# A streaming-encoder layer on one core: pairs of attention heads per visit, the last scatter on the fall-through branch, parameter vectors by one transpose

## The chip, the cores and the metric

The kernel runs on one core of a Trainium2 chip. The metric is device time in microseconds (us) of one execution, lower is better. Below, TensorE (PE in the profile) does the matmuls, VectorE is DVE, ScalarE is ACT, GpSimd is POOL and SyncE is SP; SP, ACT and POOL also issue DMA transfers.

## The reference

One layer over 256 tokens of width 2048, float32:

```
xn = rmsnorm(x, norm_mix);  p = xn @ w_in                  # 2048 x 6400, four mixers read parts of p
yA = RWKV-7 mixer (8 heads of 64; a recurrence over tokens, lora terms w2, a2, g2, vectors mu, w0, a0, k_k, k_a, r_k)
yB = chunked band attention (8 heads of 64, relative bias)
yC = differential attention (4 heads, two maps each, T5 bias, rms norm per head)
yD = b * short_conv3(c * h)
x += concat(yA, yB, yC, yD) @ w_out
x += MoE(rmsnorm(x, norm_ffn))    # router: best of 4 groups, then 2 of its 8 experts; 32 experts, hidden 256
out = rmsnorm(x, norm_final)
```

## The kernel before, in words

Every engine has its own instruction list, written out by hand, and they meet at semaphores. Matmuls with large weights are exact to float32 by splitting: ACT copies a weight block to a rounded type (`split_hi`, line 629 of the profile), DVE makes the rest (`split_lo`, L1574), and TensorE multiplies high by high, high by low and low by high.

**The granule.** A granule is a quarter of a 256-column block of `w_in` (or half a block's share of `w_out`): one `split_hi`, one `split_lo` and 24 matmuls of 256 columns (`in_granule`, L972). There are 100 of `w_in` and 32 of `w_out`, numbered in order, and TensorE runs them as `granules(k)` between the small matmuls of the mixers, so that those have something to hide behind. I call a stop between granules for mixer work a visit. ACT's `advance(k)` and DVE's `split_lo(k)` are written into their lists at matching places, at most a few granules ahead.

**The start.** SP loads `x` in two DMAs (rows 0 to 127, rows 128 to 255; L343), then the first blocks of `w_in` (L373). ACT issues the identity and `norm_mix` (L573, L574); POOL issues `mu` and 17 other parameter loads, six of them read with one 4-byte element per partition (`cols(...)`, L484 and L490). ACT squares the first half of `x` (L576), POOL takes the power and scales the identity (`diag0`); TensorE multiplies x by that diagonal, which transposes and normalises (`x_transpose`, L933, banks b = 0 to 7, token halves m = 0 and 1). TensorE runs filler matmuls (`warm`, L922) while it waits. ACT (`x_high`, L590) and DVE (`x_low`, L1562) take the banks out into the halves xTr; then granules 0 to 7 run.

**The mixers.** `bon`, then natural-order transposes of three tensors with a granule after each (L917), four Gram visits with a granule after each (L1068, L1076), the inversion, the scan. Attention: for heads i = 0 to 7 (B) the order on TensorE is `scores(i+1)`, granule, `transpose_probs(i)`, granule, `values(i)`; `scores` contracts over 64 rows (64x128 tile, L1187 and L1188), rows 0 to 63 for even heads and 64 to 127 for odd ones; `values` writes 64 output partitions (128x64 tile, L1224 to L1226). C heads have two maps in one `scores`, one on rows 0 to 63 and one on rows 64 to 127, and full-size `values`.

**The router.** After the output projection, DVE computes the logits' ranks in small instructions; `keys` (L1947) waits for TensorE's ranks, `select` (L1936) builds the gather matrix and TensorE gathers (L1341).

**The experts.** Eight quads (2 of each group) of `gate_up` (L1371) and `down` (L1393, last one L1412), with weights in ten slots that SP refills as TensorE frees them. After the last quad there is `pe.If(more)` around code that runs only if a group got too many tokens (L1506); then, for both cases, the last scatter (L1351, L1352). DVE adds the scattered rows 128 to 255 to the residual, read and written in a permuted layout (`add_scattered`, L1992). ACT squares both halves (L899, L902), POOL multiplies by the gain (`x2z`, L559) and takes the powers (L479), DVE scales rows 0 to 127 (L2070), ACT rows 128 to 255 (L907), and SP stores the output in four DMAs (L450).

Of the kernel before, what the change touches and what calls it, by code (L numbers as in the profile page):

```python
# [79 lines left out]
def build(nc, A, out):  # L80
# [3 lines left out]
    with ctx:  # L84
# [32 lines left out]
        xs, xsq, gain1, diag = at(112, NM, DM), at(128, NM, DM), at(144, KT), at(144.25, NM, P)  # L117
        gain_nat = at(145.5, P)[0:KT, :]
# [34 lines left out]
        yg2, sq_dump, x2n, gain3 = at_r("yg2", 160, 2, 2, 512), at(144, 512), at(112, NM, DM), at(176, DM)  # L153
        x2z = at(128, DM)
# [20 lines left out]
        mu, omu = sb("mu", [P, 14]), sb("omu", [P, 14])  # L175
        w0h, a0h = sb("w0h", [P, AT]), sb("a0h", [P, AT])
        k_k, k_a, ok_a, r_k = sb("k_k", [P, AT]), sb("k_a", [P, AT]), sb("ok_a", [P, AT]), sb("r_k", [P, AT])
# [6 lines left out]
        cw = sb("cw", [P, 3, AT])  # L184
# [35 lines left out]
        def x_bank(b):  # L220
# [8 lines left out]
        x_ld = [sem(f"x_ld{m}") for m in range(NM)]  # L229
# [17 lines left out]
            wo_ev sq_done x2p_done x2o_done tx_ps txa_ev txb_ev lgm_ps rw_scaled gate_half logit_dif exp_done z_done h_half  # L247
# [67 lines left out]

        def backwards(t):

            return t.rearrange("p (m t) -> p m t", m=NM)[:, :, ::-1]
# [22 lines left out]
        def _(sp):  # L341
            for m in range(NM):
                sp.dma_start(xs[:, m, :], x_v[m]).then_inc(x_ld[m], 16)  # L343
# [86 lines left out]
            with sp.If(more):  # L430
                for n in ("low_used", "high_used"):
                    sp.wait_ge(s[n], NGR * NU_GROUP // 2 + CREDIT)
                for nb in range(4):
                    sp.wait_ge(x2_st[nb], 16)
                sp.dma_start(x2o_nat, x2_cols).then_inc(x2o_ld, 16)
# [10 lines left out]
            for m in range(NM):  # L446
                for half in range(2):
                    sp.wait_ge(s[("go", "sq3_done")[m]], 2 * half + (2, 10)[m])
                    part = slice(half * 1024, (half + 1) * 1024)
                    sp.dma_start(out_v[m][:, part], x2n[:, m, part]).then_inc(out_st, 16)  # L450
            sp.wait_ge(out_st, 32 * NM)


        NPAR = 17
# [3 lines left out]
        def _(pool):  # L458
# [4 lines left out]
                (w0h[:, :], cols(A["rwkv_w0"])), (a0h[:, :], cols(A["rwkv_a0"])),  # L463
                (k_k[:, :], cols(A["rwkv_k_k"])), (k_a[:, :], cols(A["rwkv_k_a"])),
                (r_k[:, :], A["rwkv_r_k"].rearrange("l (t e) k -> (e k) (l t)", e=2)),
# [90 lines left out]
            for n in range(4):  # L556
# [3 lines left out]
                if n == 1:  # L560
                    rsqrt(st[:, 0:1])
# [973 lines left out]
        def _(v):  # L1535
# [291 lines left out]
            for i in range(NCH):  # L1827
# [3 lines left out]
                if i >= 1:  # L1831
                    out_low_c(i - 1)
# [265 lines left out]
```

## Time and profile before

| | us |
|---|---|
| median of 3 runs (lowest, highest) | 975.29 (975.19, 976.81) |
| the profiled execution, its own time | 975.61 |
| its span, first to last instruction | 973.8 |
| TensorE busy | 951.4 of the span (98%) |
| DVE, ACT, POOL busy | 437.8 (45%), 282.2 (29%), 79.9 (8%) |
| mean granted TensorE clock | 0.995 |

Read it so: TensorE is busy nearly all the time, so the time changes only where TensorE waits, where its work itself gets shorter, or before its first and after its last real matmul. Times are us from the start of the span. The DMA engines move 425 to 429 GB/s from about 580 us to 935 us.

### The profile page before, as it was taken

Reading aid. Unit: us, or ns where it says so; the run is one execution under the profiler, and the core shown is the slowest. Engines: PE = TensorE matmul, PEld = TensorE weight load, DVE = VectorE, ACT = ScalarE, POOL = GpSimd, SP = SyncE. Lnnn points to the kernel's source line nnn. Section 1 sums busy time; section 2 is a strip of 40 time slices with the busy share of each in tenths; the row PEclk is TensorE's granted clock in tenths of the full one; section 3 lists DMA queues with packets and bytes.
Section 4 is the critical chain, followed back from the end, with each engine's and each line's share of the span. In section 5 each row is a group of like instructions: output and inputs, shape, how many; then the busy total and the mean of one; then the engine's idle time right before and its main releaser. Section 6 shows DMA issues by size and latency. Waiting matters only on the chain.

```text
span 973.8 us, 18328 instructions
## 1 busy us (share of the span) xinstructions
PE 951.4 (98%) x8110; PEld 741.2 (76%) x8110; DVE 437.8 (45%) x693; ACT 282.2 (29%) x458; POOL 79.9 (8%) x87
## 2 busy tenths in 40 slices
PE   8999999999999999999999999999999999999994
PEld 8999999999999999988877656565665656566551
DVE  5657947443656567675443132231414232241404
ACT  6455543232236566545530010100100010010104
POOL 6010003132000000520000000000000000000002
PEclk9999999999999999999999999999999999999998
DMA  9795543233344444699988999999999999999993
GB/s 287 204 286 164 160 129 126 86 94 123 108 125 140 141 138 132 238 306 403 337 336 351 412 395 428 428 427 427 427 427 426 429 427 424 428 428 426 427 404 136
DMA packets 83122, 285.83 MB, mean 294 GB/s; under 512 B 3868, under 2 KB 55288, under 8 KB 69728
## 3 DMA queue, kind: packets, MB, share of 16 engines
q1 hardware_dynamic: 80896, 279.98, 74.4%
q0 software_dynamic: 1824, 4.04, 1.7%
q8 instruction: 66, 1.08, 0.5%
q10 hardware_dynamic: 320, 0.60, 0.2%
q14 instruction: 16, 0.13, 0.0%
HBM read 280.39 MB, written 4.22 MB: 292 GB/s over the span
## 4 chain that ended last, share of the span: by engine, by line
PE 82%; DMA 6%; DVE 5%; ACT 3%; issue 2%; SPq 1%; POOL 0%; DVEq 0%; ACTq 0%; POOLq 0%
PE bank L972 22%; PE bank L1371 22%; PE bank L1393 9%; PE bank L1341 5%; DMA arena<-in_expert_w_gate 4%; PE bank L989 3%; PE bank L991 3%; PE bank L990 3%; DMA arena<-in_w_in 2%; PE bank L917 2%; DVE ring_r L1574 2%; PE bank L1351 1%; PE bank L1412 1%; PE bank L1352 1%; PE bank L1091 1%
## 5 line engine op out<-in xcount | busy, mean ns | idle before, releaser
L972 PE MATMUL bank<-xTr,hi 128*128 128x256 f32 x1344 | 249.1, 287 | 2.1 <-DVE ring_r L1574 2.0
L1371 PE MATMUL bank<-arena 128*64 128x256 f32 x2048 | 229.4, 380 | 0.7 <-DMA arena<-in_expert_w_gate 0.5
L1574 DVE TENSOR_TENSOR ring_r<-arena,hi 128x1024 fp32r<-128x1024 f32 x132 | 163.6, 1251 | 132.6 <-ACT hi L629 130.8
L972 PEld LDWEIGHTS bank<-xTr,hi 128*128 128x128 f32 x1344 | 208.8, 191 | 8.7 <-issue 4.5
L1371 PEld LDWEIGHTS bank<-arena 128*64 128x64 f32 x2048 | 146.0, 137 | 78.4 <-issue 10.8
L972 PE MATMUL bank<-xTr,ring_r 128*128 128x256 f32 x672 | 189.9, 283 | 0.0
L629 ACT ACTIVATE hi<-arena 128x1024 fp32r<-128x1024 f32 x132 | 138.6, 1060 | 112.0 <-PE bank L972 77.4
L972 PEld LDWEIGHTS bank<-xTr,ring_r 128*128 128x128 f32 x672 | 128.6, 191 | 0.0
L1393 PE MATMUL bank<-arena,const 128*64 128x512 f32 x448 | 100.8, 597 | 0.0
L1992 DVE TENSOR_TENSOR arena<-arena,bank 128x512 f32<-128x512 f32 x60 | 63.9, 1111 | 40.5 <-PE bank L1352 40.5
L1393 PEld LDWEIGHTS bank<-arena,const 128*64 128x64 f32 x448 | 30.3, 137 | 54.5 <-issue 52.0
L1341 PEld LDWEIGHTS bank<-Sel,arena 128*128 128x128 f32 x512 | 59.0, 192 | 9.9 <-issue 8.8
L1341 PE MATMUL bank<-Sel,arena 128*128 128x128 f32 x512 | 62.5, 278 | 0.7 <-DVE keys L1947 0.7
L1943 DVE TENSOR_TENSOR arena<-bank,gain_pt 128x512 f32<-128x512 f32 x32 | 22.1, 692 | 89.3 <-PE bank L1341 89.3
L849 ACT ACTIVATE g<-bank,coef 128x256 f32<-128x256 f32 x16 | 7.6, 473 | 155.9 <-PE bank L1371 155.9
L989 PE MATMUL bank<-hi,yTr 128*128 128x512 f32 x128 | 50.4, 394 | 0.0
L2003 DVE SCALAR_TENSOR_TENSOR lora<-g,bank 128x256 f32<-128x256 f32 x16 | 6.7, 422 | 96.5 <-ACT g L849 96.5
L991 PE MATMUL bank<-ring_r,yTr 128*128 128x512 f32 x128 | 49.9, 390 | 0.0
L990 PE MATMUL bank<-hi,yTr 128*128 128x512 f32 x128 | 49.8, 389 | 0.0
L571 ACT ACTIVATE arena<-bank 128x512 f32<-128x512 f32 (+3 forms) x53 | 29.9, 564 | 65.3 <-PE bank L1091 40.4
L1996 DVE TENSOR_TENSOR yg<-bank,yg 128x512 fp32r<-128x512 f32 x32 | 21.0, 676 | 60.8 <-ACT yg L841 60.8
L972 PE MATMUL bank<-hi,xTr 128*128 128x256 f32 x256 | 48.2, 289 | 0.0
(331 smaller groups left out, 945.6 us busy)
## 6 DMA issues: line engine op xcount, KB each, us to landing
arena<-in_expert_w_up SPq DMA_DIRECT2D x30, 2048.0 KB, 22.5
arena<-in_expert_w_gate SPq DMA_DIRECT2D x29, 2048.0 KB, 24.3
arena<-in_w_in SPq DMA_DIRECT2D x50, 1024.0 KB, 5.3
arena<-in_expert_w_down SPq DMA_DIRECT2D x24, 2048.0 KB, 22.9
arena<-in_w_out SPq DMA_DIRECT2D x16, 1024.0 KB, 8.0
arena<-in_expert_w_down SPq DMA_DIRECT2D x14, 1024.0 KB, 13.1
arena<-in_expert_w_gate SPq DMA_DIRECT2D x6, 1024.0 KB, 7.7
arena<-in_expert_w_up SPq DMA_DIRECT2D x4, 1024.0 KB, 8.8
```

The lines of the kernel that those rows point to most:

```text
L571: step(A_(dst, src, ACT.Copy, **kw), signal)
L629: A_(hi[:, g % NHI, :], ring[:, n % 2, q, :], ACT.Copy).then_inc(s["hi_done"], 1)
L972: ins = MM(PJ[n % 2][:, h * U:(h + 1) * U], a, b, start=h + q + tt + k == 0, stop=h == 1 and q == 3 and tt == 3 and k == 2)
L989: MM(o_, yTr[:, 0, t, tok], wh[:, tt, :], start=t == 0, stop=False)
L990: MM(o_, yTr[:, 1, t, tok], wh[:, tt, :], start=False, stop=False)
L991: ins = MM(o_, yTr[:, 0, t, tok], wl[:, tt, :], start=False, stop=t == KT - 1)
L1341: ins = MM(bk[:, k * P:(k + 1) * P], src[:, m, t, :], Sel[:, m, :], start=m == 0, stop=m == NM - 1)
L1371: ins = MM(bank[7 if last and st_ else 2 + st_][CAP * a:CAP * a + CAP, c // 2 * U:(c // 2 + 1) * U], xg[:, t, CAP * a:CAP * a + CAP], slot ...
L1393: ins = MM(bank[4 + n][CAP * a:CAP * a + CAP, :], hT[:, st_, k, CAP * a:CAP * a + CAP], slot(b + a)[:, k * DM + n * 512:k * DM + (n + 1) * ...
L1574: TT(ring_r[:, n % 2, q, :], ring[:, n % 2, q, :], hi[:, g % NHI, :].bitcast(f32), ALU.subtract).then_inc(s["lo_done"], 1)
L1943: TT(xg[:, 4 * b:4 * b + 4, :], bk[:, :].rearrange("p (t n) -> p t n", t=4), gain_pt[:, 4 * b:4 * b + 4].unsqueeze(2).to_broadcast([P, 4, ...
L1992: TT(dst.rearrange(natural_, t=KT) if end else dst, t, bk[:, :].rearrange(natural_, t=KT), ALU.add).then_inc(s["sct_ev"], 1)
```

## The change

Parameter vectors: eight vectors (62 rows of 512 bytes) are loaded by eight DMAs on ACT's queue into one tile, transposed by one matmul and copied by one ACT instruction; POOL's loads drop from 17 to 11 and `mu` leaves POOL. The second half of `x` comes in two DMAs. The order of the first granules changes on all engines, and the 512 KB load of constants moves from before the first granule to after `keep(0)`.

```
-                if b % 2 == 0 and b < 2 * LEAD:          # ACT; the same on DVE
+                x_high(b)
+                if b % 2 == 1 and b < 2 * LEAD:
                     split_hi()
-                x_high(b)
             advance(4)
             keep(0)
+            act.dma_start(const[:, P:], A["const"][:, P:]).then_inc(const_ld, 16)
+            advance(1)
 ...
-            pe.wait_ge(gain_ld, 16)
-            nc.tensor.transpose(PJ[0][:, 0:KT], gain_nat, ident[0:KT, 0:KT]).then_inc(gain_ld, 1)
+            pe.wait_ge(gain_ld, 16 * NVECS)
+            nc.tensor.transpose(PJ[0][:, 0:NVEC], vec_nat, ident[0:NVEC, 0:NVEC]).then_inc(gain_ld, 1)
             warm(26)
 ...
+            first_high(0)      # 8 matmuls high*high; waits hi_done q+1, xhi_done 4q+4
+            first_high(1)
+            first_low(0)       # 16 matmuls; waits xlo_done 4q+4, lo_done q+1
+            x_transpose(7, 0)
+            x_transpose(7, 1).then_inc(s["xt_ready"], 1)
+            first_high(2)
+            first_low(1)
+            first_high(3)
+            first_low(2)
+            first_low(3)
```

Mixers: the three natural-order transposes run in one visit, then `granules(3)`; Gram visits come two at a time, then `granules(2)`. Attention on TensorE (ACT and DVE follow):

```
+            for p in range(NBH // 2):
+                for i in (2 * p, 2 * p + 1):
+                    if p >= 1:
+                        values(i - 2)
+                    transpose_probs(i)
+                for i in (2 * p + 2, 2 * p + 3):
+                    if i <= NBH:
+                        scores(i)
+                granules(4 if i < NBH else 3)
```

and for the C heads `values`, `transpose_probs`, `scores`, `transpose_out`, `granules(3)`. Before this loop `scores(0)` and `scores(1)` run together. Router: the two instructions L1930 and L1931 move from before `keys` to after `select(0)`.

Tail: ACT copies the residual rows 128 to 255 to natural order during the last quad (`rows_natural`), so that the four adds read and write plain rows; ACT squares two of their blocks and DVE the other two; POOL multiplies three blocks by the gain, then takes both powers; DVE scales the fourth block itself; the output goes in five stores.

```
-            with pe.If(more):
+            with pe.If(1 - more):
+                last_scatter(2 * NGR - 1)
+            with pe.Else():
                 ...
-            p_ = more * (2 * NGR * (ROUNDS - 1)) + (2 * NGR - 1)
-            for n in range(4): ... scatter(1, 0, ...); scatter(1, 1, ...)
+                last_scatter(2 * NGR * ROUNDS - 1)
```

## Rows read from the trace of the kernel before

**Rows 1.** The page, busy time of each engine, share of the span.

```profile
PE 951.4 (98%) x8110; PEld 741.2 (76%) x8110; DVE 437.8 (45%) x693; ACT 282.2 (29%) x458; POOL 79.9 (8%) x87
```

**Rows 2.** Waits of PE: waiter, releaser, us in total, times, longest.

```profile
PE bank L1351 <- DVE yg L1996: 2.2, 1, 2.2
PE bank L972 <- DVE ring_r L1574: 2.0, 3, 1.1
```

**Rows 3.** Timeline of PE, start: start, us, engine, instruction, [idle before <-releaser].

```profile
1.41 4.92 PE L922 MATMUL bank<-ones 128*128 128x128 bf16 x52 [1.41 <-POOL ones L483]
6.75 0.20 PE L938 MATMUL bank<-const,arena 16*128 16x16 f32 x1 [0.42 <-DMA arena<-in_norm_mix]
6.89 1.63 PE L922 MATMUL bank<-ones 128*128 128x128 bf16 x26
9.62 1.60 PE L933 MATMUL bank<-arena 128*128 128x128 f32 x12 [1.10 <-POOL arena L487]
...
16.84 0.48 PE L972 MATMUL bank<-xTr,hi 128*128 128x256 f32 x2
```

**Rows 4.** Timeline of ACT, start.

```profile
1.19 0.44 ACTq L574 DMA_DIRECT2D arena<-in_norm_mix  x1
...
12.70 1.06 ACT L629 ACTIVATE hi<-arena 128x1024 fp32r<-128x1024 f32 x1 [1.23 <-DMA arena<-in_w_in]
...
16.03 1.58 ACT L590 ACTIVATE xTr<-bank,arena 128x256 fp32r<-128x256 f32 x4
```

**Rows 5.** Timeline of PE, granule 7.

```profile
37.90 0.38 PE L972 MATMUL bank<-xTr,hi 128*128 128x256 f32 x1 [0.67 <-DVE ring_r L1574]
```

**Rows 6.** Chain of waits, granules in the Gram stage: start, us, what.

```profile
136.18 3.07 PE bank L972 x24
...
149.18 8.83 PE bank L972 x72
```

**Rows 7.** Timeline of PE, one B head: granules, scores, granules.

```profile
317.98 0.50 PE L972 MATMUL bank<-hi,xTr 128*128 128x256 f32 x2
...
325.02 0.49 PE L1187 MATMUL bank<-arena 64*128 64x128 f32 x2
...
325.87 0.50 PE L972 MATMUL bank<-xTr,hi 128*128 128x256 f32 x2
```

**Rows 8.** Timeline of PE, the scores of one C head.

```profile
348.74 0.50 PE L1187 MATMUL bank<-arena 64*128 64x128 f32 x4
...
349.61 0.50 PE L972 MATMUL bank<-xTr,hi 128*128 128x256 f32 x2
```

**Rows 9.** Busy time by stretch, attention: window us, PE, PEld, DVE, ACT, POOL busy, clock.

```profile
282.50:401.60 119.10, 118.88 (x955) 111.94 (x954) 77.20 (x187) 68.85 (x142) 4.98 (x7) 1.00 0.47 148
```

**Rows 10.** Timeline, the router, one of two equal steps.

```profile
510.65 0.17 DVE L1931 TENSOR_TENSOR e_dif<-lg,rt 128x8 f32<-128x8 f32 x1
```

**Rows 11.** Busy time by stretch, first quad; DMA share and GB/s stand last.

```profile
518.00:520.00 2.00, 2.00 (x22) 1.35 (x20) 0.00 (x0) 0.00 (x0) 0.00 (x0) 1.00 0.24 91
```

**Rows 12.** Source line 1506: ns min/median/max, first and last start us.

```profile
L1506 PEldq COMPARE_BRANCH  x1: 4466/4466/4466, 953.4 to 953.4; - x1
```

**Rows 13.** Timeline, the tail.

```profile
958.04 0.49 PE L1351 MATMUL bank<-yg,SelT 128*128 128x512 f32 x1 [2.21 <-DVE yg L1996]
...
959.25 4.01 DVE L1992 TENSOR_TENSOR arena<-arena,bank 128x512 f32<-128x512 f32 x4 [1.97 <-PE bank L1352]
...
960.41 1.29 POOL L559 TENSOR_TENSOR arena<-arena 128x512 f32<-128x512 f32 x1 [454.23 <-DVE arena L1992]
...
964.31 1.41 DVE L2070 SCALAR_TENSOR_TENSOR arena<-bank,st,arena 128x512 f32<-128x512 f32 x2 [0.80 <-POOL st L479]
```

**Rows 14.** Busy time by stretch, the tail; the granted clock stands third from last.

```profile
955.80:958.00 2.20, 0.02 (x2) 0.00 (x0) 0.69 (x1) 0.60 (x1) 0.00 (x0) 1.00 0.00 0
...
964.60:966.00 1.40, 0.00 (x0) 0.00 (x0) 1.33 (x4) 0.72 (x2) 1.24 (x2) 0.50 0.00 0
```

**Rows 15.** DMA of the last 10 us in 40 slices of 0.25 us from 964.

```profile
GB/s 0 0 0 0 0 0 0 0 0 0 279 426 442 377 426 148 0 393 393 426 426 410 49 0 246 442 426 393 426 164 246 410 410 426 393 213 0 0 0 0
```

More of the change, by code:

```diff
@@ L341, in _ @@
         def _(sp):
[L342 to L343 removed]
+            sp.dma_start(xs[:, 0, :], x_v[0]).then_inc(x_ld[0], 16)
+            for n, part in ((1, slice(0, DM // 2)), (2, slice(DM // 2, DM))):
+                sp.dma_start(xs[:, 1, part], x_v[1][:, part]).then_inc(x_ld[n], 16)
             def moe_unit(g, k, later=False, half=None):
@@ L445, in _, with store_out @@
             sp.dma_start(gain3, bc(A["norm_final"])).then_inc(gain3_ld, 16)
[L446 to L454, printed above, removed]
+            def store_out(m, lo, up):
+                sp.dma_start(out_v[m][:, lo:up], x2n[:, m, lo:up]).then_inc(out_st, 16)
+            sp.wait_ge(s["go"], 2)
+            store_out(0, 0, 1024)
+            sp.wait_ge(s["sq3_done"], 10)
+            store_out(1, 0, 1024)
+            sp.wait_ge(s["go"], 4)
+            store_out(0, 1024, 2048)
+            sp.wait_ge(s["sq3_done"], 11)
+            store_out(1, 1024, 1536)
+            sp.wait_ge(s["go"], 5)
+            store_out(1, 1536, 2048)
+            sp.wait_ge(out_st, 16 * 5)
+        NPAR = 11
+        NVECS = 8
         NRSTD = 2 * NM + NCH + 3
@@ L555, in _ @@
             pool.wait_ge(gain3_ld, 16)
-            for n in range(4):
+            for n in range(3):
                 cols_ = slice(n * 512, (n + 1) * 512)
@@ L1192, in _ @@
             scores(0)
+            scores(1)
             granules(2)
@@ L1505, in _, with last_scatter @@
                 quad(q, q // 2, q % 2, q == 0, q == 2 * NGR - 1)
-            with pe.If(more):
+            def last_scatter(p_):
+                for n in range(4):
+                    pe.wait_ge(s["yg_lo"], p_ * 4 + (n + 1))
+                    src = yg[:, n] if n < 2 else yg2[:, n - 2]
+                    scatter(1, 0, bank[n], src, on_top=True)
+                    scatter(1, 1, bank[4 + n], src)
+            with pe.If(1 - more):
+                last_scatter(2 * NGR - 1)
+            with pe.Else():
                 for n in range(4):
@@ L1525, in _ @@
                 residual_first()
-            p_ = more * (2 * NGR * (ROUNDS - 1)) + (2 * NGR - 1)
-            for n in range(4):
-                pe.wait_ge(s["yg_lo"], p_ * 4 + (n + 1))
-                src = yg[:, n] if n < 2 else yg2[:, n - 2]
-                scatter(1, 0, bank[n], src, on_top=True)
-                scatter(1, 1, bank[4 + n], src)
+                last_scatter(2 * NGR * ROUNDS - 1)
         @block.vector
```

323 lines of the change are left out of this document (192 added, 131 removed).

## The prediction

> **What bounds the kernel now.** I read the page first. The busy line puts TensorE at 951.4 us of a 973.8 us span [rows 1], so 22.4 us of the span have no matmul in them, and other engines matter only through those. The list of waits comes next, for what TensorE waits for by name: 2.2 us once before the last scatter, 2.0 us in three stalls on `split_lo` [rows 2]. Then I read timelines at both ends. At the start TensorE runs filler matmuls from 1.41, stops 1.10 us for POOL's scaled identity, transposes x from 9.62 and starts the first granule at 16.84 [rows 3]; from 9.62 on it has work without a break until granule 7, which stalls 0.67 us (0.9 with the slow first matmul beside it) at 37.90 [rows 5]. In the middle it is 118.88 of 119.10 us busy [rows 9], so only less or shorter work on TensorE itself helps there. At the end, the last scatter starts at 958.04 [rows 13] and the span ends 16 us later.
>
> The profiled execution took 975.61 us, 1.8 more than its span, against a median of 975.29. I sum against 975.61 and take 0.3 off.
>
> **The head: +1.0 (from -0.3 to +3).** Two edits work here.
>
> First, the vectors. TensorE now runs nothing but the first 52 filler matmuls, to 6.33 = 1.41 + 4.92, until eight loads have landed, then one transpose and 26 more fillers (1.63), then the x transposes [rows 3]. ACT issued `norm_mix` at 1.19 in 0.44 us; it was in at about 6.7, 5.1 after the issue ended [rows 4, 3]. Eight issues at a pitch near 0.46 (0.44 and a gap) put the last at 1.19 + 7 x 0.46 = 4.4. With the same flight as `norm_mix` it lands at 4.4 + 0.44 + 5.1 = 9.9; if the flight overlaps a queue that is already awake, nearer 7.0. I take 8.3: transpose (0.2), fillers (1.63), x transposes at 10.1, +0.5 on 9.62. ACT's table load is pushed behind the issues, to about 4.8 to 6.1, where the first square would start at 6.0; hidden, at most +0.1. POOL loses seven loads and `mu`, which costs TensorE nothing, as POOL's part there (`diag0`) waits for the square. The 512 KB of constants leave the queue ahead of the first weights; ACT's first `split_hi` waited 1.23 us for `w_in` [rows 4], and that wait was ahead of a TensorE that had transposes to do, so I count no gain. The constants are now issued at about 31 and wanted at about 41: hidden.
>
> Second, the order. Before, ACT did split, four bank copies, split, four bank copies [rows 4]. A copy is 1.55 / 4 = 0.39 us and a split 1.06 [rows 4]. Now the first split stands behind four copies, and TensorE gets the high parts of granules 0 and 1 (8 matmuls each, a third of a granule's 2.88 below, so 0.96 each) without waiting for DVE. By adding up ACT's list from 13.7, where its copies began before, banks 0 and 1 and the first split end at about 16.3, banks 2 and 3 and the second at 18.9. TensorE's transposes end near 16.8 as before, its first high part runs to 17.8, and then it waits for ACT: 1.4 us of idle, by this addition between 0.5 and 2. In return DVE is given more lead, and the stall of 0.9 at 37.90 goes [rows 5]; what is late next is still `split_lo`, which has 1.25 us of work per 2.9 us granule. Net +0.5. Together +1.0.
>
> **Mixer visits: -0.5 (-0.8 to 0).** A lone granule between two Gram visits took 3.07, a run of three 8.83 [rows 6]. With g for a granule and e for the entry after a visit, g + e = 3.07 and 3g + e = 8.83: g = 2.88, e = 0.19. Two natural transpose visits and two Gram visits are merged away, four entries, 0.76, of which the small matmuls that now follow each other give some back: 0.5. More buffers are asked of ACT and DVE at once, and TensorE might wait for them: hence 0 at the other end.
>
> **Attention: -3.6 (-4.5 to -0.5).** One B head before spans 317.98 to 325.87, 7.89 us [rows 7]. Two granules take 5.76 at 2.88, which leaves 2.13 for scores, transposes and values. Scores of one B head take 325.87 - 325.02 = 0.85 [rows 7]. A C head has two maps, one on each half of the rows, and its double scores take 349.61 - 348.74 = 0.87 [rows 8]. So two score sets on different row halves run beside each other almost whole. The change puts an even and an odd B head next to each other, which are just such halves: 0.87 instead of 1.70 per pair, 0.83 saved; four pairs give 3.3. The number of granules is unchanged. ACT and DVE follow in pairs: over the stretch they were busy 68.85 and 77.20 of 119.10 us [rows 9], so for a pair's 14.9 us of TensorE DVE has some 10 us of work and ACT 9. With four granules (11.5 us) between scores and the transposes that need the probabilities, that is covered, but DVE's `split_lo` for those four granules must be let in between; if it is not, the price is one granule's wait per pair. One of the three stalls of [rows 2], 0.5 us, lies near 300, behind the first head, where the old order gave the softmax one granule; with four it goes: -0.3 to -0.5. Small extras (entries saved, changes between tile shapes added) I leave at +0.2. -3.3 - 0.5 + 0.2 = -3.6.
>
> Weighed against this is a rule. The C head's 0.87 shows two 64-row tiles at once [rows 8]. The Trainium skill, TensorEngine Tiling (Array Packing), section Key Properties, says the same, that tiles operate independently, and in the point before it that a change of tiling mode drains TensorE. By that second point the visits count by their mode changes: six per pair before (into values, into scores, out of scores, twice over) and six after, with values and transposes alternating, so that merging saves none of them and the saved entries are no gain; if the drains ate the overlap too, only the stall's 0.5 would be left, which is the first rival.
>
> **Router: -0.35 (-0.4 to 0).** Two DVE steps of 0.17 [rows 10] leave the path on which TensorE waits for `keys`, and nothing is queued there that must have them sooner. The weights' stream behind it does not hold the gain back: in the first quad the DMA engines move only 91 GB/s at a share of 0.24 [rows 11], they wait for TensorE to free slots.
>
> **The tail: -2.8 (-3.6 to -0.9).** TensorE's branch instruction at `pe.If(more)` took 4.466 us, from 953.4 to 957.9 [rows 12]. Up to 955.8 it was hidden behind queued matmuls; from there to 958.0 TensorE was 0.02 us busy, with the clock at 1.00 [rows 14]. The waits put this on DVE's last `yg` [rows 2], but the scatter that starts at 958.04 uses the first block of it, finished well before; the row named last is not the cause. After, the path that all inputs take falls through: the scatter starts at about 955.8, -2.2. Behind this row stands a page: the Trainium skill, Runtime: NRT & Kernel Launch, section Instruction fetch mechanics, says a taken branch whose target lies outside the fetched pages forces a DMA fetch before execution goes on. The 4.466 us agree with it.
>
> Then what followed the scatter. DVE's four permuted adds took 4.01, 1.0 each [rows 13]; plain rows should be near 0.7, so z is ready 1 us sooner. POOL does three products instead of two before its powers, 1.29 each [rows 13], so it is POOL that sets the end: products from about 958.1 to 962.4, powers of 0.56 with a gap to about 963.7. Row-0 scaling starts at about 963.1 against 964.31 [rows 13]. ACT scales rows 128 to 255 until about 966, DVE finishes its own block at 966.6. The stores before filled five slices of 0.25 us at some 426 GB/s per 512 KB [rows 15], so 2 MB need 20 slices, 5.0 us. Before, with gaps between, they ran from 966.5, 2.2 after the scaling began, to 973.0 (slices 11 to 36 of [rows 15]), and the span ended 0.8 behind them. After, they start at 963.1 + 2.2 = 965.3 and nearly touch each other, so the data ends near 970.3 and the span, with a last short store, at 970.9 to 971.1. 973.8 - 971.0 = 2.8. Bounds: if the branch gains nothing, only the denser stores, -0.9; if the stores start at 964.5, -3.6.
>
> **Sum:** 1.0 - 0.5 - 3.6 - 0.35 - 2.8 = -6.25; 975.61 - 6.25 = 969.4, less 0.3: 969.0.
>
> **Rivals.** Chances stand behind each; the forecast has 0.58.
>
> *The pairs give only the stall (0.14).* The merged scores run one after the other. For it: TensorE would have to write one bank set for both heads, and the order of emission decides whether the halves alternate. Against it: the C heads [rows 8]. Attention is -0.5: 972.1.
>
> *The start goes cold (0.12).* TensorE idles from 6.33 until the vectors are in. In the tail it idled 2.2 us with the granted clock still 1.00, while from 964.6 on, behind the last of the 16 scatter matmuls that began at 958.04, it stood at 0.50, the 1.2 GHz level [rows 14]. The forecast idle of 2 us lies between the two; if the clock falls, the fillers and x transposes (1.6 us per twelve [rows 3]) take twice as long until it is back: +2.5 to 3 on the head, 971.8.
>
> *The tail gains only its stores (0.09).* A taken branch stands somewhere else on the common path, or the fetch comes with the fall-through too, so that the change doesn't do what it says: 970.9. It takes both the 4.466 us and the clock as before.
>
> *Slower than before (0.04).* One mechanism: the eight small loads. If each load waits for the one before it by the time of a whole small transfer rather than by its issue, the eighth lands late and everything to the first granule moves with it. The x transposes begin 1.83 (0.2 and 1.63) behind the landing, so the head costs landing + 1.83 - 9.62 + 0.5; it eats the other parts' 7.25 from a landing at 14.5, 1.2 us per load, and reaches +1.95 at 16.5. The time is then 976 to 977. Against it: an issue takes ACT 0.44 [rows 4], and nothing in it waits for landing.
>
> *Attention starves (0.03):* DVE's splits stand behind a pair's softmax and TensorE waits 1 us per pair, 973.
>
> **The range.** The bounds of the terms around 969.0 give 966.8 to 971 or so; to leave no more than 2 in 10 out, I reach up through the rivals at 972 to 973.0. A measurement of this kernel can tell 0.2%, 1.95 us, from no change. Faster is then below 973.3: the forecast and the first three rivals, with a part of the tails of each, 0.88; within 0.2%: 0.08; slower: 0.04.
>
> **What would show it.** First x transpose at 10.1 (right) or past 12 (cold or late; the granted clock between 6 and 16 tells which). An idle of TensorE of 1 to 2 us behind the first high part near 18, and no stall at granule 7. Scores of a B pair near 0.87 rather than 1.7, and a stretch for the B pairs 3.3 shorter. A branch row of well under 1 us and the scatter within 0.1 us of the last `down` matmul. Stores without gaps in the DMA slices. The prediction is wrong if TensorE's busy sum has not fallen by about 3, or if the tail from the last `down` matmul to the end is still over 16 us (18.0 before).

## The result and the profile after

The changed kernel takes 974.11 us (median of 20 runs, 973.55 to 974.94); the kernel before, run beside it, 975.29 (20 runs, 974.35 to 977.62). The ratio is 0.9984, with a 95% interval of 0.9978 to 0.9991: 1.2 us faster, where 969.0 was forecast, with a range from 966.8 to 973.0. The direction was right; the size was not, and the time lies outside the range. The profiled execution took 974.03, with a span of 972.1.

TensorE's timeline in the two profiles gives where the time went. Times are the starts of the same work, in us:

| point | before | changed | difference | forecast for the part |
|---|---|---|---|---|
| first x transpose | 9.62 | 12.82 | +3.20 | |
| granules 0 to 7 done | 40.96 | 45.78 | +4.82 | head +1.0 |
| first scores of attention | 282.58 | 286.73 | +4.15 | mixers -0.5, came -0.67 |
| last granules of `w_in` and `w_out` done | 503.09 | 503.80 | +0.71 | attention -3.6, came -3.44 |
| first gather | 511.60 | 511.89 | +0.29 | router -0.35, came -0.42 |
| last `down` matmul | 955.23 | 955.31 | +0.08 | experts 0, came -0.21 |
| last scatter begins | 958.04 | 955.83 | -2.21 | branch -2.2, came -2.29 |
| end | 973.80 | 972.13 | -1.67 | rest of the tail -0.6, came +0.54 |

The list of TensorE's waits after, columns as in [rows 2]:

```profile
PE bank L981 <- DMA arena<-in_conv_w: 3.9, 1, 3.9
...
PE bank L1046 <- DVE ring_r L1668: 1.3, 2, 1.1
PE bank L999 <- ACT hi L653: 1.2, 1, 1.2
```

The wait for the last scatter in [rows 2] is gone. Here are the branch row of TensorE's sequencer (durations in ns: least, median, most) and, in the second fence, the last scatter's start:

```profile
L1598 PEldq COMPARE_BRANCH  x2: 84/1714/3345, 954.1 to 957.4; - x2
```

```profile
955.83 0.50 PE L1434 MATMUL bank<-yg,SelT 128*128 128x512 f32 x1
```

A wait of 3.9 us has come in at the start. The timeline of PE after, against [rows 3]:

```profile
1.41 4.54 PE L965 MATMUL bank<-ones 128*128 128x128 bf16 x52 [1.41 <-POOL ones L503]
9.81 0.33 PE L981 MATMUL bank<-const,arena 62*128 62x62 f32 x1 [3.86 <-DMA arena<-in_conv_w]
10.07 2.96 PE L965 MATMUL bank<-ones 128*128 128x128 bf16 x26
12.82 7.39 PE L976 MATMUL bank<-arena 128*128 128x128 f32 x56
...
20.22 1.21 PE L999 MATMUL bank<-xTr,hi 128*128 128x256 f32 x8
22.63 1.22 PE L999 MATMUL bank<-xTr,hi 128*128 128x256 f32 x8 [1.19 <-ACT hi L653]
```

The eight vectors are in at 9.81; the 26 fillers last 2.96 where they lasted 1.63 [rows 3], and the second high part waits 1.19 us for ACT. Busy time by stretch, the start of the changed kernel (granted clock third from last, then DMA share and GB/s):

```profile
6.00:8.00 2.00, 0.00 (x0) 0.00 (x0) 0.02 (x1) 1.95 (x2) 0.00 (x0) 0.98 0.91 301
8.00:10.00 2.00, 0.19 (x1) 0.18 (x1) 1.89 (x4) 0.00 (x0) 1.61 (x2) 0.50 1.05 386
10.00:12.00 2.00, 2.00 (x20) 1.93 (x20) 0.69 (x5) 0.83 (x3) 0.98 (x2) 0.50 1.10 355
12.00:14.00 2.00, 2.00 (x16) 2.00 (x14) 0.97 (x5) 0.00 (x0) 1.69 (x4) 0.50 1.10 347
14.00:16.00 2.00, 2.00 (x16) 2.00 (x16) 0.00 (x0) 0.00 (x0) 2.00 (x5) 0.81 1.14 356
```

TensorE is idle from 6 on, the clock stands at 0.50 (1.2 GHz) from 8 to 14, and fillers and x transposes run at it. Two more engines matter there. The timelines of POOL and DVE at the start of the changed kernel:

```profile
8.29 1.55 POOL L499 TENSOR_TENSOR st<-st,mhalf 128x1 f32<-128x1 f32 x1 [6.93 <-DVE st L1630]
9.94 0.71 POOL L506 TENSOR_SCALAR arena<-const,st 128x128 f32<-128x128 f32 x1
...
8.21 1.23 DVE L1636 CUSTOM_DVE_ANT_0 arena<-arena 128x1024 f32<-128x1024 f32 x1
```

POOL's power took 0.57 before, when DVE was idle beside it:

```profile
8.28 0.57 POOL L479 TENSOR_TENSOR st<-st,mhalf 128x1 f32<-128x1 f32 x1 [5.33 <-DVE st L1541]
```

So even without the vectors the scaled identity would have been ready at 10.65, not at 9.56.

### The profile page after: what moved, and what is told of

Its sections match the earlier page's. It is cut to its first block, busy times and chain, and to the rows that moved or that the text cites. A ratio compares the mean times of both kernels' runs of the same rounds, so it can differ in the third digit from the quotient of the medians.

```text
span 972.1 us, 18331 instructions
## 1 busy us (share of the span) xinstructions
PE 949.7 (98%) x8110; PEld 740.2 (76%) x8110; DVE 438.6 (45%) x701; ACT 282.9 (29%) x454; POOL 74.5 (8%) x79
## 4 chain that ended last, share of the span: by engine, by line
PE 91%; DVE 4%; ACT 2%; issue 1%; DMA 1%; POOL 1%; ACTq 0%; DVEq 0%; POOLq 0%
PE bank L1046 24%; PE bank L1454 23%; PE bank L1476 10%; PE bank L1424 6%; PE bank L1063 3%; PE bank L1065 3%; PE bank L1064 3%; PE bank L960 2%; PE bank L1434 2%; PE bank L1495 1%; PE bank L1435 1%; PE bank L1166 1%; DVE ring_r L1668 1%; PE bank L1012 1%; PE bank L1183 1%
## 5 line engine op out<-in xcount | busy, mean ns | idle before, releaser
L1046 PE MATMUL bank<-xTr,hi 128*128 128x256 f32 x1280 | 235.6, 286 | 1.5 <-DVE ring_r L1668 1.3
L1046 PEld LDWEIGHTS bank<-xTr,hi 128*128 128x128 f32 x1280 | 199.2, 192 | 6.7 <-issue 3.5
L1046 PE MATMUL bank<-xTr,ring_r 128*128 128x256 f32 x640 | 181.0, 283 | 0.0
L1046 PEld LDWEIGHTS bank<-xTr,ring_r 128*128 128x128 f32 x640 | 122.6, 192 | 0.0
L2087 DVE TENSOR_TENSOR arena<-arena,bank 128x512 f32<-128x512 f32 x56 | 60.0, 1118 | 38.6 <-PE bank L1435 38.6
```

The lines of the kernel that those rows point to most:

```text
L1046: ins = MM(PJ[n % 2][:, h * U:(h + 1) * U], a, b, start=h + q + tt + k == 0, stop=h == 1 and q == 3 and tt == 3 and k == 2)
L2087: TT(t, t, bk[:, :].rearrange("p (q t) -> p q t", t=KT), ALU.add).then_inc(s["sct_ev"], 1)
```

## The experiments: the head

Each run below has behind its time the ratio to the kernel before, run beside it (975.4 us; 976.2 beside the last two runs), with its 95% interval. The changed kernel's 974.1 was measured beside a kernel before of 975.3.

**More fillers.**

```
-            warm(52)
+            warm(124)
```

> The changed kernel with 124 filler matmuls instead of 52 ahead of the wait for the vectors, nothing else. Theory (the head lost because the vectors landed at 9.81 and TensorE, idle 3.9 us before, fell to half its clock until about 14.5): the 72 more fillers run at 0.053 us each to about 9.8, the granted clock stays at 1.00, the 26 fillers behind the transpose take 1.4 instead of 2.75, the x transposes begin near 11.4 instead of 12.82, and the 64 of them take 7.2 instead of 8.2. About 2.2 us faster than the changed kernel: 971.9. Rival (the clock is a by-mark; ACT's bank copies set the pace from there): the first transposes are earlier, but TensorE waits longer for ACT before the first granules; under 0.5 us faster, 973.7.

Measured: 972.84 us (0.9974, 0.9963 to 0.9984), 1.3 faster than the changed kernel. The x transposes and the first granule in this run, in PE's timeline, then two stretches of its fillers:

```profile
12.77 6.47 PE L976 MATMUL bank<-arena 128*128 128x128 f32 x56
19.25 1.21 PE L999 MATMUL bank<-xTr,hi 128*128 128x256 f32 x8
```

```profile
2.00:4.00 2.00, 2.00 (x22) 2.00 (x20) 0.00 (x0) 0.00 (x0) 0.00 (x0) 1.00 0.78 277
8.00:10.00 2.00, 2.00 (x39) 2.00 (x37) 1.74 (x4) 0.00 (x0) 1.61 (x2) 1.00 1.03 378
```

The granted clock stays at 1.00 throughout. From the x transposes to the first granule it took 6.48 instead of 7.40, so the slower clock costs about 0.9 us in these transposes, beside what it adds to the 26 fillers. But the 124 fillers took 0.078 us each on average, not 0.053, and ran past the landing, to 11.1, so the x transposes still began at 12.77. By their starts the fillers followed each other at 0.107 us up to about 7 and at 0.056 behind it, although the granted clock reads 1.00 in both; 0.107 is also their pitch in the changed kernel behind its idle, at 0.50. The gain I had expected from the start itself was lost to my own fillers.

**The vectors' transpose behind the first x transposes.**

```
+            warm(100)
-            pe.wait_ge(gain_ld, 16 * NVECS)
-            nc.tensor.transpose(PJ[0][:, 0:NVEC], ...)
-            warm(26)
             for b in range(7):
                 x_transpose(b, 0)
+            pe.wait_ge(gain_ld, 16 * NVECS)
+            nc.tensor.transpose(PJ[0][:, 0:NVEC], ...)
```

(ACT's copy of the vectors moves behind its last square.)

> The changed kernel, but TensorE transposes the vectors behind the x transposes of the first token half, ACT copies them out behind its last square, and the 26 fillers stand with the first ones (100 before the wait for the scaled identity). Theory (the wait for eight loads is what moved the start): the x transposes start when POOL's scaled identity is there, at 10.7, the clock stays up, 3.2 us faster than the changed kernel: 970.9. Rival (something else in the new order of the first granules costs the 4.8 us): at most 1 us faster, 973.1.

Measured: 972.81 us (0.9976, 0.9967 to 0.9985). That is 1.3 faster than the changed kernel, where 3.2 was expected. In the profile the x transposes begin at 10.19 and granules 0 to 7 are done at 42.60 (the expectations call this point the start of granule 8; a small matmul stands between), 3.2 earlier than in the changed kernel, as the theory said. But only 2.9 of it are left at the first gather and 2.0 at the last scatter. POOL in this run:

```profile
8.22 0.54 POOL L499 TENSOR_TENSOR st<-st,mhalf 128x1 f32<-128x1 f32 x1 [6.86 <-DVE st L1629]
8.86 1.19 POOL L506 TENSOR_SCALAR arena<-const,st 128x128 f32<-128x128 f32 x1
```

Here the power is short already and the scaling long (1.19 for 0.61 in the kernel before). Two questions came out of this: who eats the gain in the experts' stage, and why 10.19 and not 9.6.

**DVE behind POOL's power, then behind POOL's scaled identity.**

```
             variance(0)
+            v.wait_ge(s["rstd_done"], 1)       # in the second run: diag0_done
```

> As the kernel with the vectors' transpose moved back, and DVE's squares of the second half of x wait until POOL's first power is done. Theory (POOL's power took 1.55 us beside DVE's square-and-sum and 0.57 without it, so the scaled identity was ready at 10.65 instead of 9.56): the power is back at 0.57, the x transposes begin near 9.6, 1.0 us faster than the kernel without this wait: 969.9. Rival (the 1.55 has another cause, or the second half's scale is now late and takes the gain back): no change against that kernel, 970.9.

Measured: 972.59 us (0.9972, 0.9960 to 0.9984), 0.2 from the run without this wait, and the x transposes began later, at 10.68. The wait kept the power short, but it moved DVE's square-and-sum further into the scaling, which is longer than without the wait. POOL in this run:

```profile
8.23 0.54 POOL L499 TENSOR_TENSOR st<-st,mhalf 128x1 f32<-128x1 f32 x1 [6.88 <-DVE st L1629]
8.87 1.66 POOL L506 TENSOR_SCALAR arena<-const,st 128x128 f32<-128x128 f32 x1
```

> As the kernel with the vectors' transpose moved back, and DVE's squares of the second half of x wait until POOL's scaled identity is done. Theory (a POOL instruction that falls beside DVE's square-and-sum lasts until that one ends: the power took 1.55 in the changed kernel, the scaling 1.19 and 1.66 in the last two kernels, 0.57 and 0.61 alone): both POOL instructions are back at 0.55 and 0.61, the x transposes begin at 9.6 instead of 10.19 and granule 8 begins at 42.0 instead of 42.6. Rival (POOL's scaling is slow for another reason, or the second half's scale comes late and TensorE waits for it in the middle of the transposes): granule 8 not before 42.6. End: 0.6 earlier or less.

Measured: 971.42 us (0.9959, 0.9946 to 0.9973). POOL's two instructions take 0.54 and 0.61. The square ran late in this profile, so the x transposes began at 9.97 and the second half's scale came 0.17 late, with granules 0 to 7 done at 42.63: by the mark I had set, the rival's. Yet the median is 1.4 lower than with the collision, and the runs lie between 971.2 and 971.6 where they lay between 971.8 and 974.5. That the collision falls differently from run to run would explain it: the head without any wait, profiled again in the light-stream run below, had a power of 1.51 where it had 0.54 above, and began its x transposes at 11.04 instead of 10.19. None of the longer executions of one kernel was profiled, so this stays argued.

What a collision costs can be read from five profiles. POOL's instruction beside DVE's square-and-sum ended 0.4 to 0.5 us behind the end of DVE's each time: the power at 9.84 and 10.08 where DVE's ended at 9.44 and 9.68 (the changed kernel, the light-stream run), the scaling at 10.05, 10.05 and 10.53 where it ended at 9.56, 9.57 and 10.15 (more fillers, vectors later, the first wait). That is a little less than POOL's instruction takes alone (0.54 and 0.61), as if its work began only shortly before DVE's ended.

**Whole first granules.** The split ahead of every second pair of copies again, all x transposes first, then granules 0 to 3 whole.

```
-            first_high(0)
-            first_high(1)
-            first_low(0)
             x_transpose(7, 0)
             x_transpose(7, 1).then_inc(s["xt_ready"], 1)
-            first_high(2)
-            ...
+            for q in range(4):
+                first_whole(q)
```

> The same kernel with the order of the first granules put back: a split ahead of every second pair of copies, all x transposes first, then whole granules. Theory (the new order waits for ACT between the high parts and gives back only the stall at granule 7, +1.5 and -0.9): granule 8 begins 0.6 earlier than without this edit, 41.4. Rival (the new order is a gain once the start is early): granule 8 later than without this edit, 42.3 or more, with the stall of 0.7 to 0.9 ahead of it.

Measured: 970.11 us (0.9947, 0.9933 to 0.9960), 1.3 faster. Granules 0 to 7 are done at 41.17 instead of 42.63, of which 0.1 is an earlier start of the x transposes (9.85 for 9.97): the new order costs about 1.3 us and earns nothing, since the stall at granule 7 is absent without it too. So I had credited the wrong edit.

**The constants later, on the kernel before.**

```
-            act.dma_start(const[:, P:], A["const"][:, P:]).then_inc(const_ld, 16)    # ahead of the copies
             advance(4)
             keep(0)
+            act.dma_start(const[:, P:], A["const"][:, P:]).then_inc(const_ld, 16)
```

> The kernel before with one edit of the change alone: the 512 KB of constants are issued behind keep(0) instead of ahead of the first granules, with DVE's wait for them moved to its first use. Theory (the stall at granule 7 came from weights that landed late, ACT's split waited for them until 31.29 in the kernel before, and the constants were ahead of them in the DMA engines): that split starts by 30.5, the stall of 0.7 at 37.9 goes, granule 8 begins at 40.1 instead of 40.97. Rival (POOL's loads of single 4-byte elements fill the engines, not the constants, or the tanh ahead of the splits makes the stall): granule 8 at 40.8 or later.

Measured: 974.84 us against 976.15 (0.9989, 0.9979 to 0.9999), just clear of no change. Granules 0 to 7 are done at 40.12 instead of 40.96, 23.20 us behind the start of the first one instead of 24.12, and the stall is gone; half of it, 0.42, is left at the first gather. ACT's split in the kernel before, then (second fence) in this run:

```profile
31.29 1.06 ACT L629 ACTIVATE hi<-arena 128x1024 fp32r<-128x1024 f32 x1 [5.98 <-DMA arena<-in_w_in]
```

```profile
28.29 1.06 ACT L628 ACTIVATE hi<-arena 128x1024 fp32r<-128x1024 f32 x1 [3.86 <-DMA arena<-in_w_in]
```

The split waits for weights, and they land 3 us sooner when 512 KB of constants are not ahead of them. The edit that I had put at nothing is the one that removes the stall.

## The experiments: attention and the experts' stream

A pair of B heads in the changed kernel, timeline of PE:

```profile
313.72 0.43 PE L1298 MATMUL bank<-arena 128*64 128x128 f32 x2
...
314.52 0.55 PE L960 MATMUL bank<-const,arena 128*128 128x128 f32 x3
315.00 0.43 PE L1298 MATMUL bank<-arena 128*64 128x128 f32 x2
...
315.80 0.55 PE L960 MATMUL bank<-const,arena 128*128 128x128 f32 x3
316.28 0.50 PE L1260 MATMUL bank<-arena 64*128 64x128 f32 x4
...
317.14 0.39 PE L1046 MATMUL bank<-hi,xTr 128*128 128x256 f32 x1
...
328.85 0.32 PE L1298 MATMUL bank<-arena 128*64 128x128 f32 x1
```

Both scores take 0.86 (316.28 to 317.14), as the C head's two maps did [rows 8], and the cycle of two heads is 15.13 (313.72 to 328.85) where it was twice 7.9 [rows 7]. The three transposes of a head take 0.48 here (314.52 to 315.00), since they stand between values; before they stood between granules and took 0.25 by the matmuls' starts (320.94 to 321.19).

**The two scores apart.** On whole first granules.

```
-                for i in (2 * p + 2, 2 * p + 3):
-                    if i <= NBH:
-                        scores(i)
-                granules(4 if i < NBH else 3)
+                scores(2 * p + 2)
+                granules(1)
+                if 2 * p + 3 <= NBH:
+                    scores(2 * p + 3)
+                granules(3 if i < NBH else 2)
```

> The kernel with whole first granules, and a granule between the two scores of each pair of B heads; the pair 0, 1 ahead of the loop stays. Theory (two scores on different halves of the rows run beside each other, 0.86 us for both, only if they stand next to each other): each pair takes 0.84 for its second scores again and one more entry, about 0.9 a pair, 2.6 us more for three pairs before the end of the input projection. Rival (what the pairs save is the visits' entries alone): 0.1 to 0.3 a pair, 0.6 more.

Measured: 974.21 us (0.9986, 0.9977 to 0.9995), 4.1 slower than the 970.11 it stands on. A cycle is 16.15 (310.31 to 326.46), 1.0 more than with the scores together, so the theory holds: 0.85 for scores that no longer overlap, the rest for one more entry. The three pairs explain 3.0 us. The remaining 0.8 at the first gather is not of the scores: my edit also runs one granule more behind the last pair and one fewer later, and a wait of 0.4 for `split_lo` came in the output granules.

**Values first.**

```
                 for i in (2 * p, 2 * p + 1):
                     if p >= 1:
                         values(i - 2)
+                for i in (2 * p, 2 * p + 1):
                     transpose_probs(i)
```

> The kernel with whole first granules, and in each visit of a pair of B heads TensorE runs both values before both transposes (they alternated). Theory (a change between the 128x64 tile of the values and the 128x128 of the transposes costs about 0.2 us, and the alternation has two changes too many): a pair's cycle goes from 15.13 to 14.75, three pairs give 1.1 to 1.2 before the last granules of the input projection. Of that the experts' weight stream lets only a part through: last scatter 0.2 to 1.2 earlier. Rival (the 0.2 is the wait for the copied probabilities, or a start-up of each small group whatever stands ahead of it): cycle 15.1 as before, no change.

Measured: 968.31 us (0.9924, 0.9910 to 0.9938), 1.8 faster than its base, more than I expected. PE in this run:

```profile
309.93 0.43 PE L1306 MATMUL bank<-arena 128*64 128x128 f32 x2
310.19 0.27 PE L1307 MATMUL bank<-arena 128*64 128x128 f32 x1
310.20 0.32 PE L1306 MATMUL bank<-arena 128*64 128x128 f32 x1
...
311.00 0.87 PE L960 MATMUL bank<-const,arena 128*128 128x128 f32 x6
311.80 0.50 PE L1268 MATMUL bank<-arena 64*128 64x128 f32 x4
...
324.36 0.43 PE L1306 MATMUL bank<-arena 128*64 128x128 f32 x2
```

The cycle is 14.43, 0.70 less. Six transposes take 0.80 instead of twice 0.48, which is the change of tile saved. The values of both heads take 1.07 instead of twice 0.80: they write different halves of the columns (output partitions 0 to 63 and 64 to 127), and their matmuls run beside each other like the scores (above, one of each head starts at 310.19 and 310.20). On the rule that I had weighed (Trainium skill, TensorEngine Tiling (Array Packing), Key Properties): both of its points show here. By the matmuls' starts, a change of tile shape leaves 0.2 us after the last one ahead of it where the same shape goes on after 0.11 to 0.16, and tiles on different halves run in parallel, of rows and of columns.

**A lighter stream.** Both runs leave out half of four expert weight loads, so their output is another in that part.

```
-                    moe_unit(g, k)
+                    moe_unit(g, k, half=0 if g == 2 and k in (4, 5, 6, 7) else None)
```

> The kernel with the vectors' transpose moved back, where four of the third group's expert weight loads bring only one half (4 MB less, 9.8 us of DMA time at 428 GB/s; the other half keeps older weights, so this part of the output is another). Theory (the experts' weight stream ends last as well: it ran at 428 GB/s to 935, TensorE came 2.9 us sooner to the experts and only 2.0 sooner to the last scatter, with a wait of 0.4 for gate weights at 920): no such wait, the stage from the first gather to the last down matmul shrinks by 0.9 to 443.4 or less, and the median falls by 1 or more, to 971.8, with less spread between runs. Rival (the loss is TensorE's own, or a matter of this one profile): stage and median as in that kernel, 444.3 and 972.8.

Measured: 972.06 us (0.9968, 0.9957 to 0.9979). TensorE's wait for gate weights (0.4 us in the run without this edit) is gone, and the stage from the first gather to the last `down` matmul is 443.33 instead of 444.28, as expected. The median fell by 0.75 only, and the spread did not shrink (971.2 to 973.5).

> The kernel before with the same 4 MB left out (again another output there). Theory: the wait of 0.5 at 922 goes, the stage from the first gather to the last down matmul goes from 443.6 to about 443.0, the median from 975.4 to 974.6, and the highest of its runs (977.7) comes down too. Rival (the weight stream holds nothing back before the change either): 975.4 and the same spread.

Measured: 973.04 us against 975.42 (0.9977, 0.9967 to 0.9987): 2.4 faster, three times what I expected. The stage shrinks by 0.7 (the last `down` matmul at 954.60 instead of 955.23). The rest is in the branch, of which this run's row is the first fence and the last scatter's start, in PE's timeline, the second:

```profile
L1506 PEldq COMPARE_BRANCH  x1: 3730/3730/3730, 950.8 to 950.8; - x1
```

```profile
955.13 0.50 PE L1351 MATMUL bank<-yg,SelT 128*128 128x512 f32 x1
```

It still takes 3.7 us, but it begins at 950.8 instead of 953.4 [rows 12]. The sequencer reaches the branch sooner because the last weights no longer hold it back, and the fetch is over while queued `down` matmuls still run. The 2.2 us that were open in [rows 14] were the branch and the late weights together; without the late weights hardly any of them is left. The length of the taken branch is not fixed either: to the same target it lasted 4.466 us [rows 12], 3.73 here, and 3.49 with the constants later:

```profile
L1506 PEldq COMPARE_BRANCH  x1: 3486/3486/3486, 953.1 to 953.1; - x1
```

There the last scatter began at 956.80, and 1.2 us lay open instead of 2.2. So the profile of the kernel before shows a long one; what sets the length is not shown.

## The experiments: the tail

**The branch alone, on the kernel before.**

```
-            with pe.If(more):
+            with pe.If(1 - more):
+                last_scatter(2 * NGR - 1)
+            with pe.Else():
...
+                last_scatter(2 * NGR * ROUNDS - 1)
```

> The kernel before with only TensorE's last branch turned round, so that the last scatter stands on the path that falls through. Theory (the taken branch costs the fetch, 4.47 us, of which 2.2 lay open): the scatter starts at 955.8 instead of 958.04 and the end moves by nearly all of it, 2.0 to 2.2 us faster than the kernel before: 973.2. Rival (what follows the scatter in the old tail was set by something else, or the scatter waited for DVE's last block): within 0.5 us of the kernel before, 975.1.

Measured: 974.03 us (0.9982, 0.9973 to 0.9991), 1.4 faster in the median, and 2.04 in the profile (971.76 for 973.80), whose kernel before has the long branch. The scatter starts at 955.79, as in the changed kernel. Its branch rows after:

```profile
L1514 PEldq COMPARE_BRANCH  x2: 84/1714/3345, 953.6 to 957.4; - x2
```

The one on the path takes 0.084 us; a jump of 3.3 us now stands behind the last scatter matmuls, where nothing waits for TensorE. (Trainium skill, Runtime: NRT & Kernel Launch, Instruction fetch mechanics, has a taken branch wait for a fetch when its target lies outside the fetched pages; the two durations agree with it.) From the last scatter to the end it is 15.97 here and 16.30 in the changed kernel, so the rest of the new tail loses 0.3. The changed kernel's tail, timelines of POOL and DVE:

```profile
960.91 1.51 POOL L578 TENSOR_TENSOR arena<-arena 128x512 f32<-128x512 f32 x1 [0.16 <-POOL arena L578]
962.50 1.55 POOL L499 TENSOR_TENSOR st<-st,mhalf 128x1 f32<-128x1 f32 x2
...
961.60 1.37 DVE L2159 CUSTOM_DVE_ANT_0 arena<-arena 128x512 f32<-128x512 f32 x1
...
963.52 2.73 DVE L2176 SCALAR_TENSOR_TENSOR arena<-bank,st,arena 128x512 f32<-128x512 f32 x4 [0.16 <-POOL st L499]
```

POOL's third product and DVE's last square-and-sum lie beside each other and both are long (1.51 for 1.27, 1.37 for 0.82 of the one ahead of it), both powers stand behind them, and all scaling behind the powers. Of the two powers the first, beside DVE, takes 0.88, the second 0.55. The stores of the changed kernel, 40 slices of 0.25 us up to the end:

```profile
GB/s 0 0 0 0 0 0 0 0 0 0 0 0 0 0 131 377 426 360 426 459 393 410 377 410 393 410 377 426 410 393 303 418 377 385 393 336 0 0 0 0
```

They touch, as forecast, but take 22 slices, 5.5 us.

**The power for rows 0 to 127 earlier** (behind POOL's second product).

> The kernel with whole first granules, and at the end POOL takes the power for rows 0 to 127 after its second product instead of after its third. Theory (DVE's scaling of rows 0 to 127 waits for a power that stands behind a product it does not need, and the stores follow it): that scaling starts about 0.8 earlier, 3.2 instead of 4.0 behind the first scatter's... counted from the last scatter's start, 6.9 instead of 7.7; the first store 0.8 earlier, the end 0.3 to 0.8 earlier. Rival (the rows 128 to 255 set the end, and their power is no earlier): no change, or 0.2 later.

Measured: 969.93 us (0.9941, 0.9927 to 0.9954), 0.2 faster. The scaling of rows 0 to 127 starts 7.03 behind the scatter, 0.7 sooner, but the end is 16.28 behind it: a gap now stands between the first and the second store, since the power for rows 128 to 255 is no earlier. The rival was right in the main.

> Values first and the early power together, on the kernel with whole first granules. Theory: the sum of the two, 0.5 to 1.9 faster than 970.1: 969.0. Rival (the experts' weight stream takes the attention's part, the rows 128 to 255 the tail's part): 970.0.

Measured: 967.99 us (0.9920, 0.9907 to 0.9934): the sum of both edits, 2.1 below 970.11.

**Two products on POOL instead of three.** DVE scales blocks 2 and 3 of rows 128 to 255.

```
-            for n in range(3):          # POOL, and ACT's scaling
+            for n in range(2):
...
+            for n in (2, 3):            # DVE
                 STT(x2n[:, 1, cols_], x2n[:, 1, cols_], st[:, 1:2], gain3[:, cols_], ...)
```

> Whole first granules, values first, and at the end POOL makes two products and then both powers; DVE scales blocks 2 and 3 of rows 128 to 255 itself, ACT blocks 0 and 1. Theory (POOL's third product stands ahead of both powers and so ahead of all scaling; moving only one power past it left a gap between the first two stores): both powers are done 7.7 behind the last scatter's start instead of 8.3, both first stores go out a microsecond sooner, the stores touch each other, and the end comes 0.5 to 0.9 sooner than with the early power alone: 15.5 behind the last scatter's start, 967.3 in all. Rival (DVE's last block or the data's own 5.3 us at 400 GB/s set the end): 16.2 and 968.0.

Measured: 967.37 us against 976.15 (0.9907, 0.9892 to 0.9922). From the last scatter to the end it is 15.71, where it was 16.28 with three products and the early power: POOL's products did set most of it, though ACT also scales one block less here, which this run does not separate. The stores of this run, 40 slices of 0.25 us up to the end (965.6):

```profile
GB/s 0 0 0 0 0 0 0 0 0 0 0 0 0 0 246 426 393 410 442 393 410 393 393 393 410 377 442 377 410 377 352 393 369 393 377 213 0 0 0 0
```

Twenty-two slices without a gap, at some 395 GB/s. The fullest slices of [rows 15] had 426 to 446 GB/s, but no whole store had it. This kernel is 8.8 us faster than the kernel before beside it, and by the medians 6.7 faster than the changed one (967.37 to 974.11), which was measured beside a kernel before lower by 0.9.

## Why the prediction missed, point by point

- *The head, +1.0 forecast, +4.82 came.* This is the step that failed, with 3.8 of the 4.6 us by which the span missed its -6.25. Two of its terms made the miss. The landing, +1.5: I took 8.3 between bounds of 7.0 and 9.9, and it was 9.81; the row at hand, `norm_mix` with 5.1 of flight [rows 3, 4], gave the upper bound, and nothing in the trace spoke for an overlap that would shorten the flight. The clock, +2.2: I put it at nothing in the sum and made it a rival with 0.12, though the forecast's own idle (2 us) lay between the one at 1.00 and the one at 0.50; with 3.9 us of idle the clock fell, +1.3 in the fillers and +0.9 in the transposes. The third term, the order, came near its +0.5 by luck: the idle behind the first high part came (1.19 us, 1.4 forecast) and the stall of 0.9 went, but it went with the constants' later load, which I had put at nothing, and the order alone costs about 1.3.
- *DVE beside POOL* was not in the prediction at all. I had written that POOL's part waits for the square and so costs nothing, and had not looked at what else was moved into that moment. At the start it is hidden behind the vectors in the changed kernel and shows only once they are out of the way; in the tail it is on the path.
- *Mixer visits, -0.5:* -0.67, inside its range; no run took this edit alone.
- *Attention, -3.6:* -3.44. The scores beside each other were right; a pair saved 0.7 and not 0.83, since the transposes of its two heads now stand between values and take 0.5 us more together, of which fewer entries into granules give back some 0.3. I had left both inside a lump of 0.2 for the whole stage. The -0.5 for a stall near 300 rests on a misreading: the three stalls on `split_lo` of [rows 2] lie at 37.90, 100.16 and 104.42, and near 300 TensorE waited 0.22 us for ACT's copy of the probabilities, ahead of the first values. That wait is gone in the changed kernel and was not tested by itself. The first rival, that only the stall would be gained, fell.

The row of the longest stall and the one near 300, in PE's timeline of the kernel before:

```profile
104.42 0.39 PE L972 MATMUL bank<-xTr,hi 128*128 128x256 f32 x1 [1.13 <-DVE ring_r L1574]
...
300.51 0.43 PE L1224 MATMUL bank<-arena 128*64 128x128 f32 x2 [0.22 <-ACT arena L571]
```

- *Router, -0.35:* -0.42, right.
- *The experts:* I had written that the stream does not hold the gain back, from one window with a DMA share of 0.24 at 518 to 520 [rows 11]. That is true there and not later. Longer stretches of the kernel before, columns as in [rows 11]:

```profile
518.00:560.00 42.00, 41.77 (x360) 28.45 (x358) 6.28 (x14) 2.10 (x5) 0.00 (x0) 1.00 0.93 377
580.00:935.00 355.00, 354.55 (x2642) 215.67 (x2640) 102.82 (x145) 27.14 (x56) 0.00 (x0) 1.00 1.01 427
```

TensorE waits 0.5 us for gate weights at 922. A gain ahead of the experts arrives at their end less 0.3 to 0.9 us (stages of 443.4 to 444.3 against 443.33 with the lighter stream). In the changed kernel nothing was lost, because it came to the experts no earlier than before.
- *The branch, -2.2:* -2.29 in the profile. The cause was half told: the fetch was open because late weights let the sequencer reach the branch late, and because it was a long one.
- *The rest of the tail, -0.6:* +0.54. Scaling started at 963.52 and not 963.1, as POOL's third product and its first power were lengthened beside DVE; and 2 MB took 5.5 us, not the 5.0 of full slices (in [rows 15] each 512 KB already took more than five slices).
- *What would show it:* "first x transpose past 12 (cold or late)" was both, cold and late. TensorE's busy sum fell by 1.7, not 3, as work at half the clock counts as busy.

## What to carry to other kernels

Price a load that joins a queue at its issue plus the flight that its neighbour showed (5.1 us forecast from `norm_mix`, 5.2 came for the eighth); take an earlier landing only if a row shows one, and put nothing that waits for it ahead of work that does not need it. Price an idle stretch of TensorE by what its clock does to the work behind it, and put small tiles that use different halves of the array next to each other, values as well as scores. Before crediting an edit with a stall that goes, look at who was waiting for what there; and look over the whole length of a stage before saying that a stream has room.

## What the runs showed of the hardware that I had not expected

- A POOL instruction beside DVE's square-and-sum is long, and at the start of the kernel it ended 0.4 to 0.5 us behind it each time: the power 1.55 instead of 0.57 us, the scaling of 128x128 1.66 instead of 0.61. DVE's own can be long too, 1.37 instead of 0.69 to 0.82 beside POOL's product of 1.51.
- A taken branch costs its 3.3 to 4.5 us from when the sequencer reaches it, not from when the engine runs dry; of 4.47 us from 953.4 on 2.2 lay open, of 3.73 from 950.8 on almost nothing.
- The first fillers run at a pitch of 0.107 us and later ones at 0.056 while the granted clock reads 1.00 for both; in the changed kernel the pitch behind the idle is 0.107 at a granted clock of 0.50.
- Matmuls with different 64-column tiles run beside each other as those with different 64-row tiles do: two heads' values in 1.07 us instead of 1.60.
